# A hybrid decoder step: the selected value pages go through GpSimd's queue into two slots of the weight ring

### Which function is being tuned?

```python
kg = ksb[bi, blocks, :, ki]                # selected keys, from the paged cache
vg = vsb[bi, blocks, :, ki]                # selected values, from the paged cache
logits = jnp.einsum("bqkgd,bkqjsd->bkgqjs", qc, kg).astype(jnp.float32) * SCALE + bias
p = masked_softmax(logits.reshape(logits.shape[:4] + (-1,)), mask.reshape(mask.shape[:4] + (-1,)))
return jnp.einsum("bkgqm,bkqmd->bqkgd", p, vg.reshape(vg.shape[:3] + (-1, HEAD_DIM)))
...
o_nsa = gates[..., 0:1] * o_cmp + gates[..., 1:2] * o_sel + gates[..., 2:3] * o_win
```

### Which lines change?

The selected values leave the page slots. GpSimd issues their 64 transfers into slots 0 and 1 of the weight ring, once `ada2` is used up: eight units behind rounds 4 and 5 of the odd MoBA values, eight between the odd key units. SyncE no longer issues them, so the window values follow the window keys in its stream. The first MLP panels, which need the same two slots, now wait for one more step of TensorE's count, the first quarter of the first half of the output projection. On ScalarE the fifth square root of the head norms, with its wait for the sums, stood ahead of all six evictions of the `ada2` conditioning rows; it now stands behind the first four.

```diff
-KV_CMP, KV_MK, KV_MV, KV_SK, KV_WK, KV_SV, KV_WV, KV_END = 0, 32, 96, 160, 176, 184, 200, 208
+KV_CMP, KV_MK, KV_MV, KV_SK, KV_WK, KV_WV, KV_END = 0, 32, 96, 160, 176, 184, 192
...
+        chosen = ring[:, 0:2, :].rearrange("p s (u g c) -> p (s u) g c", u=8, g=4)
...
-            nsa_units(KV_SV, 384, lambda r, u: in_turn(r * 16 + 2 * u), range(KVS))
...
+            def chosen_values(first, end):
+
+                pool.wait_ge(N.mm_done, 4 * W_OUT_START)
+                for u in range(first, end):
+                    low, high = (pages_at(2 * u + at_page, 2, mybir.EngineType.Pool) for at_page in (0, 4 * PAGES))
+                    for g, page in enumerate((low[0], high[0], low[1], high[1])):
+                        pool.dma_start(chosen[:, u, g, :], selected[page, :, 384:384 + P].rearrange("n p c -> (n p) c")
+                                       ).then_inc(ring_full[u // 8], 16)
+
             for r in range(3, TS):
                 odd_values(r)
+                if r in (4, 5):
+                    chosen_values(4 * r - 16, 4 * r - 12)
             for u in range(1, 16, 2):
                 odd_keys(u)
+                if u in (7, 9, 11, 13):
+                    chosen_values(u + 1, u + 3)
...
-                    pool.wait_ge(N.mm_done, 4 * W_OUT_START)
+                    pool.wait_ge(N.mm_done, 4 * W_OUT_START + 1)
...
             def selected_pv(u):
-                seq = KV_SV + u
-                pe.wait_ge(kv_full[seq % KVS], kv_full_value(seq))
+                if u % 8 == 0:
+                    pe.wait_ge(ring_full[u // 8], panel_full(SEQ["ada2"] + 4 + u // 8) + 16 * 32)
                 for g in range(4):
                     b, pg = u // 4 + 4 * (g % 2), 2 * (u % 4) + g // 2
-                    last = page_pv(pbuf, b, pg, kv[:, seq % KVS, P * g:P * g + P], 0, u == 0, u == 15 and pg % 2 == 1)
-                last.then_inc(kv_free[seq % KVS], 1)
+                    last = page_pv(pbuf, b, pg, chosen[:, u, g, :], 0, u == 0, u == 15 and pg % 2 == 1)
...
             f(sss[:, 16:28], sss[:, 16:28], ACT.Sqrt).then_inc(N.head_roots, 1)
+            ada_evac(2, bank[2:4], first=0, end=4)
             act.wait_ge(N.head_sums, 5)
             f(at(ss[:, 16:], (28, 2), (1, 12)), at(ss[:, 16:], (28, 2), (1, 12)), ACT.Sqrt).then_inc(N.head_roots, 1)
-            ada_evac(2, bank[2:4])
+            ada_evac(2, bank[2:4], first=4, end=6)
```

More of the change, by code:

```diff
@@ L94, in kv_full_value @@
             continue
-        total += 32 if n < KV_MK else 64 if KV_SK <= n < KV_WK or KV_SV <= n < KV_WV else 16
+        total += 32 if n < KV_MK else 64 if KV_SK <= n < KV_WK else 16
     return total
```

### What does the profiler show before the change?

The page is one execution under the profiler, slowest core; times in us unless marked ns, Lnnn a source line. Parts: engine busy times, 40 slices in busy tenths (PEclk is TensorE's granted clock), DMA queues, the critical chain, the costliest instruction groups (busy, mean ns, idle before and its releaser), DMA issues.

```text
span 1122.9 us, 20129 instructions
## 1 busy us (share of the span) xinstructions
PE 985.1 (88%) x7908; PEld 730.8 (65%) x7908; DVE 433.1 (39%) x958; ACT 257.4 (23%) x560; POOL 136.1 (12%) x178
## 2 busy tenths in 40 slices
PE   4878899974888667999899999977699999999998
PEld 2645633441346444788788888856478888878886
DVE  0344888658233371248973100059612400000000
ACT  3244111230344253132133250050112311100001
POOL 2000000110243100001011011011121111111100
PEclk9879999987987786899999999987799999999999
DMA  9995789899785834048543443444454454434441
GB/s 313 370 367 173 262 313 391 330 359 349 266 256 159 320 122 113 1 75 270 173 131 135 147 147 116 150 151 152 152 163 122 141 150 149 149 113 150 149 149 39
DMA packets 105706, 217.19 MB, mean 193 GB/s; under 512 B 20552, under 2 KB 53128, under 8 KB 105401
## 3 DMA queue, kind: packets, MB, share of 16 engines
q0 software_dynamic: 40128, 153.20, 40.4%
q1 hardware_dynamic: 63434, 57.81, 16.1%
q10 hardware_dynamic: 2064, 5.05, 1.3%
HBM read 212.72 MB, written 7.50 MB: 196 GB/s over the span
## 4 chain that ended last, share of the span: by engine, by line
PE 68%; DVE 10%; SPq 8%; DMA 6%; issue 5%; ACT 2%; ACTq 0%; POOL 0%; DVEq 0%; POOLq 0%
PE psum L1293 21%; PE psum L1284 14%; PE psum L890 6%; PE psum L1508 5%; DMA sb_arena<-in_cache_nsa_kv 4%; SPq L447 3%; PE psum L1240 3%; SPq L396 3%; PE psum L666 3%; PE psum L1254 3%; PE psum L827 2%; SPq L465 2%; DMA sb_arena<-in_cache_moba_kv 2%; PE psum L725 1%; PE psum L956 1%
## 5 line engine op out<-in xcount | busy, mean ns | idle before, releaser
L1293 PE MATMUL psum<-sb_arena,sb_ring 128*128 128x264 f32 x1024 | 230.8, 388 | 2.5 <-DVE sb_arena L2376 2.3
L1293 PEld LDWEIGHTS psum<-sb_arena,sb_ring 128*128 128x128 f32 x1024 | 195.4, 191 | 36.8 <-issue 3.1
L1284 PE MATMUL psum<-sb_hT,sb_ring 128*128 128x264 f32 x896 | 200.2, 386 | 0.0
L1284 PEld LDWEIGHTS psum<-sb_hT,sb_ring 128*128 128x128 f32 x896 | 169.9, 190 | 28.9
L666 PE MATMUL psum<-sb_cst,sb_arena 128*128 128x128 f32 (+3 forms) x451 | 74.7, 302 | 32.8 <-DMA sb_arena<-in_cache_nsa_kv 9.2
L2383 DVE SCALAR_TENSOR_TENSOR sb_xT<-psum,sb_mods,sb_xT 128x256 f32<-128x256 f32 (+1 forms) x16 | 7.7, 484 | 224.4 <-PE psum L1293 224.4
L666 PEld LDWEIGHTS psum<-sb_cst,sb_arena 128*128 128x128 f32 (+3 forms) x451 | 53.4, 151 | 52.5 <-issue 27.6
L890 PE MATMUL psum<-sb_ring,sb_hT 128*128 128x512 f32 (+1 forms) x192 | 79.1, 566 | 1.1 <-issue 1.1
L890 PEld LDWEIGHTS psum<-sb_ring,sb_hT 128*128 128x128 f32 x192 | 35.6, 190 | 44.4 <-issue 39.2
L2376 DVE TENSOR_TENSOR sb_arena<-sb_arena x16 | 19.7, 1256 | 109.6 <-ACT sb_arena L1813 51.9
L602 POOL DMA_DIRECT2D sb_ring<-in_mlp_w x28 | 24.7, 883 | 305.3 <-PE psum L1254 145.6
(11 more groups left out here) (444 smaller groups left out, 1124.2 us busy)
## 6 DMA issues: line engine op xcount, KB each, us to landing
sb_ring<-in_mlp_w POOLq DMA_DIRECT2D x64, 1024.0 KB, 6.4
sb_arena<-in_cache_moba_kv SPq DMA_DIRECT2D x108, 256.0 KB, 6.2
sb_ring<-in_attn_ada_w POOLq DMA_DIRECT2D x6, 2048.0 KB, 21.9
sb_ring<-in_mlp_ada_w POOLq DMA_DIRECT2D x6, 2048.0 KB, 13.3
sb_ring<-in_ssm_ada_w POOLq DMA_DIRECT2D x6, 2048.0 KB, 13.9
sb_ring<-in_mlp_ada_w POOLq DMA_DIRECT2D x12, 1024.0 KB, 5.8
sb_ring<-in_attn_w_in POOLq DMA_DIRECT2D x5, 2048.0 KB, 12.6
sb_arena<-in_cache_nsa_kv SPq DMA_DIRECT2D x64, 128.0 KB, 7.3
```

Of the source, the lines that this page charges most:

```text
L1284: last = mm(bank[m % 4][:, 0:T], panels[:, j, 256 * k + P * ch:256 * k + P * ch + P], hT[:, k, :], start=(k == 0), stop=(k == KC - 1))
L1293: last = mm(bank[2 * pair + c][:, 0:T], panels[:, j, 256 * f + P * c:256 * f + P * c + P], actT[:, 8 * j + f, :], start=(j == 0 and f == 0 ...
```

### What were the times without the change?

| What | Value |
|---|---|
| time, median of 3 runs | 1126.22 us (1122.38 to 1128.08) |
| profiled execution: time, span | 1124.58 us, 1122.9 us |
| TensorE busy (matmul), share of the span | 985.1 us, 88% |
| VectorE, ScalarE, GpSimd busy | 433.1, 257.4, 136.1 us |
| chain that ended last, by engine | PE 68%, DVE 10%, SyncE's queue 8%, DMA 6% |
| GpSimd's DMA queue | 40128 packets, 153.20 MB |
| SyncE's DMA queue | 63434 packets, 57.81 MB |

### What was predicted before the run?

TensorE's waits for selected values and GpSimd's issuing of odd keys were taken to set the time. A 40 us delay less 23 us gained gave plus 17, so 1143 us, 8 times in 10 between 1127 and 1160.

### Faster or slower?

The kernel now needs 2.7% more time.

The changed kernel takes 1159.84 us (median of 3 runs, 1159.19 to 1162.83) against 1126.22 before: 33.6 us slower, a ratio of 1.0268 with a 95% interval of 1.0225 to 1.0312. The profiled execution's span grew from 1122.9 to 1157.5 us, by 34.6.

The account below looks back on a forecast made before the run.

Parts of the forecast that it names:

- The gain: Late selected values and MLP panels crowding stores, both removed: 17 us at the last pairs plus 6 us ahead, together 23 us.
- The last pairs with the selected values beside them: End of the selected values on TensorE: pairs keep 3.84 us each, so the last half unit comes some 17 us earlier.
- The stretch ahead of them: Before the last pairs: first MLP panels no longer crowd the stores VectorE waited 4.0 us for; put at 6 us.
- the held-back MLP panels: MLP weights: holding back their first panels should cost nothing, as the output projection lasts 35 us before they are needed.
- The delay of the last odd key unit: Key unit 15, behind 64 new page issues on GpSimd: at least 38 us later, perhaps 43; key scores end as much later.
- The price of a value unit: On GpSimd: four issues of 2.31 us and 1.36 us ahead of them, 3.67 in all, 59 us for sixteen units.
- The waiting that could absorb the new work: GpSimd from odd-value round 4 to key unit 15: 40 of 60.7 us are its own work, so at most 20 absorb.
- The split on ScalarE: The reordered root on ScalarE was taken as nothing.
- The strongest way to the other side: GpSimd's waits absorb far more, as page numbers and issues overlap; keys come only 10 us later, for about 1113 us.

### Why was the prediction right in its direction and near the edge of its range?

The forecast was 1143 us, 1127 to 1160, slower with a chance of 0.80; measured were 1159.84, inside the range by 0.2 us only: the loss of 33.6 us is twice the 17 that were forecast. The mechanism was the one forecast. The kernel became slower because GpSimd spends 4.39 us on each of sixteen value units, 70 us in all, in the one stream that also issues odd MoBA values and odd keys. TensorE waited 24.3 us for such values and 28.9 us for such keys, where before the change it had waited 2.8 us for the values and not at all for the keys. With the 64 issues left out the kernel took 1108.69 us, 0.9795 of the kernel before. The bytes are not the cause: with an eighth of them the time stayed at 1.027 of before (a single run).

**The gain, forecast as 23 us: right in its sum, partly by luck.** With the issues left out it was 23 us (0.9795 of 1126). The last pairs with the selected values beside them, forecast to win 17 us by keeping 3.84 us each, kept it and won 17.7. The stretch ahead of them, from the scores of NSA pair 4 to those of pair 9, was put at 6 us and won 2.2 (22.65 to 20.49 us), although VectorE's wait of 4.0 us for a store was gone. The sum comes out because the reordered square root on ScalarE, put at nothing, adds about 4 us by the profiles (below). That the held-back MLP panels cost nothing was right as well: from the output projection on, the two kernels differ by 1.1 us.

**The delay of the last odd key unit, forecast as 38 to 43 us: the term that was mis-sized.** Key unit 15 was turned 52.0 us later; counted from the second product of the compressed branch, which came 3.8 us earlier, it was 24.8 us up to the key scores and 30.9 more up to key unit 15, 55.7 in all. Two parts of it, and a third behind it:

- The price of a value unit was taken from an odd key unit, 2.31 us of issues and 1.36 us ahead of them, 59 us for sixteen; they cost 70. The key unit reads its four page numbers at once, the value unit in two reads of two, and 2.07 us went by ahead of its issues. 0.71 us for each of sixteen units are 11 us.
- The waiting that could absorb the new work was put at 20 us at most. GpSimd came from the end of round 4 of the odd values to the end of key unit 15 in 118.5 us (289.25 + 2.35 to 407.80 + 2.32) instead of 60.7, 57.8 more, while the new work was 70.2: 12.4 us were absorbed. That is 8 us less than the forecast allowed: after a late transfer TensorE is late too, and GpSimd then waits for it again, 3.50 us inside round 7 and 3.73 ahead of the first odd key.
- Behind key unit 15 the granted clock was 0.50 instead of 1.00, that is 1.2 instead of 2.4 GHz, and the last keys took 16.3 us instead of 12.6 up to the end of their scores. This was not in the forecast. That the lateness caused it is not shown: with all loads behind the keys no key was late, and the key scores ran at 0.50 there too.

With the page numbers fixed and the issues kept, a unit fell to 2.11 us and the kernel to 1122.67 us, 0.9899 of before. So about half of GpSimd's price was the reading of page numbers (2.28 of 4.39 us), and the reading alone decided between a loss and a gain.

**The split on ScalarE, forecast as nothing: wrong, it gives about 4 us.** TensorE's wait for the first evicted conditioning row, in its timelines of the kernel before and of the kernel after:

```profile
273.08 0.62 PE L715 MATMUL psum<-sb_cst,sb_hT 128*32 128x9 f32 x32 [14.80 <-ACT sb_hT L1588]
```

```profile
263.26 0.62 PE L728 MATMUL psum<-sb_cst,sb_hT 128*32 128x9 f32 x32 [4.47 <-ACT sb_hT L1600]
```

The wait is 10.3 us shorter. Some of it turns into waits for MoBA values, and the compressed branch's second product starts 3.8 us earlier. The stretch from the first MoBA product to it was 42.9 us before and 38.4 to 39.2 in all five profiles with the split, and no other edit acts ahead of it; the split was not timed alone.

**The strongest way to the other side, that GpSimd's waits absorb most of the work: did not happen.** What would have come near it is another place for the loads. With all of them behind the odd keys the kernel took 1125.96 us, 0.9951 of before.

On the price of an issue, the Trainium skill, "DMA: Bandwidth & Descriptors", section "SWDGE vs HWDGE vs iDMA", says that for a transfer issued from GpSimd a core of that engine computes the descriptors in software. The traces agree in that each issue keeps GpSimd busy, 0.535 us for 64 KB and for 8 KB alike. The same page of the Trainium skill, section "Anatomy of one DMA — SWDGE (gpsimd) path", gives about 2.0 us plus the bytes at 436 GB/s for one such transfer, by which 64 KB would take an estimated 2.15 us. The selected values landed 2.5 us after their issue in the changed kernel (median), a little longer than that, and TensorE never waited for them.

### What carries over to other kernels?

An engine that issues transfers is a stream like any other: before work is put into it, add up what it does between two points that others wait for, with the reads of addresses, and compare that with the idle time there. Such idle time is worth less than it looks, since it is spread over waits that come back once everything is late (here 12.4 us of work were absorbed where 20 had been counted on). What is needed last goes behind what is needed first in the same queue, and a wait that covers eight transfers gives back much of an early start.

### What did the runs show of the hardware that I had not expected?

Reading two page numbers into registers takes longer than reading four. The reads of the kernel before on GpSimd and SyncE, four numbers each (320 to 360 us, ns least/median/most):

```profile
L396 SPq TENSOR_LOAD <-sb_pt x7: 299/302/309, 323.2 to 349.3; - x7
L396 POOLq TENSOR_LOAD <-sb_pt x7: 324/328/347, 324.9 to 351.6; - x7
```

The reads of two: SyncE's of the kernel before (364 to 438 us), and GpSimd's of the kernel after (288 to 300 us), with what follows a read for each number:

```profile
L396 SPq TENSOR_LOAD <-sb_pt x30: 463/476/507, 366.8 to 435.0; - x30
```

```profile
L397 POOLq FUSED_REGOPS  x8: 147/152/157, 291.6 to 297.2; - x8
L397 POOLq SEQ_ASSERT  x8: 18/18/18, 291.8 to 297.4; - x8
L397 POOLq TENSOR_LOAD <-sb_pt x5: 506/511/519, 291.0 to 299.8; - x5
```

On GpSimd that is 511 ns for two numbers against 328 ns for four, on SyncE 476 against 302, and 0.17 us of register work for each number besides. A value unit with its two reads so pays 1.02 us for reading where a key unit pays 0.33, which is the 0.7 us by which its price was short. Why the smaller read is the longer one no run here shows.

The granted clock of the key scores differed from run to run, and TensorE's idle time does not explain it alone. The windows give PE, PEld, DVE, ACT and POOL busy us and counts, then the granted clock, DMA share and GB/s. The key scores of the kernel before, up to key unit 15 and behind it:

```profile
331.00:360.00 29.00, 26.07 (x552) 19.17 (x553) 10.21 (x36) 12.03 (x23) 12.71 (x24) 0.65 0.62 180
360.00:372.00 12.00, 9.56 (x355) 7.27 (x357) 4.25 (x8) 5.91 (x12) 3.93 (x5) 1.00 0.56 154
```

Their counterparts in the kernel after:

```profile
352.00:412.00 60.00, 28.64 (x551) 20.92 (x552) 10.22 (x36) 12.20 (x23) 30.12 (x56) 0.56 0.48 133
412.00:428.00 16.00, 15.87 (x361) 12.22 (x360) 4.28 (x9) 6.03 (x12) 1.78 (x2) 0.50 0.60 183
```

With all value loads behind the odd keys:

```profile
350.00:380.00 30.00, 30.00 (x645) 22.79 (x647) 7.56 (x21) 12.26 (x23) 14.99 (x28) 0.50 0.70 196
```

In the kernel after, TensorE was busy for 28.6 of 60 us and then did the last keys without a wait at 0.50, in 3.7 us more than before. The kernel before had begun the key scores at a low clock too, while busy for 26.1 of 29 us, and was at 1.00 behind key unit 15. With the loads behind the keys no key was late and TensorE was busy for 30 of 30 us, yet the clock stayed at 0.50, and from their start to their end the key scores took 48.7 us instead of 40.8. Why the clock rose in one and not in the other no run here shows.
